# RWKV layer: products of the identity with ones on TensorE in stages in which it has no work of its own

## The chip, the cores and the metric

The kernel runs on one core of a Trainium2 chip. The metric is the device time of one execution in microseconds (us). The kernel before took 3256.72 us (median of three runs, 3252.83 to 3258.34).

## The reference

The program is a chain of five transformer blocks on 256 tokens of width 1024, all in f32: four blocks, each a SwiGLU layer, a mixer and a second SwiGLU layer, with a root-mean-square norm before and after each part, and then a hybrid attention block with its own SwiGLU layers. The mixers of the four blocks are windowed attention, gated linear attention, RWKV-7 time mixing and windowed attention again. The change touches only the RWKV mixer of the third block:

```python
xx = jnp.pad(x, ((0, 0), (1, 0), (0, 0)))[:, :-1] - x          # shift by one token
xr, xw, xk, xv, xa, xg = (x + xx * mu[i] for i in range(6))     # six blends
r, k, v = xr @ w_rkv[0], xk @ w_rkv[1], xv @ w_rkv[2]           # 1024 x 1024 each
w = -softplus(-(w0 + tanh(xw @ w1) @ w2)) - 0.5                 # low rank, 64
a = sigmoid(a0 + (xa @ a1) @ a2)                                # low rank, 64
g = sigmoid(xg @ g1) @ g2                                       # low rank, 160
...                                                             # kk normed per head; the state recurrence
y = (group norm of the heads + bonus) * g
out = y @ w_o
```

The recurrence over the 256 tokens is computed in chunks of 128 with products of 128x128 blocks ("core" below). The result of the whole program is the hidden state of 256 tokens by 1024.

## The kernel before

**Stages and barriers.** The program is a list of stages, and each engine runs its own part of each stage (TensorE in `def _(pe)`, lines 939 to 949; ScalarE and VectorE likewise). At the end of a stage an engine drains, raises its semaphore `done`, and waits for the `done` of the two others (`barrier`, lines 227 to 232); `passes` lets some engines go on without that wait at a few seams, but at none of the RWKV layer's own stages. So a stage of this layer is over when the last of TensorE, ScalarE and VectorE is through with it.

**Weights.** SyncE loads weight chunks into four slots `raw`. ScalarE rounds a chunk to `high` (line 303), VectorE forms the rest `low` (line 307), and TensorE multiplies in three products per term: high by high, high by low, low by high (line 520), with operands of type fp32r. A chunk of 256 columns is 48 products of 256 columns. `high` and `low` have two buffers each.

**The RWKV layer**, in the order of its stages (`rwkv`, list at line 2083):

- the crossing (`cross`, not turned, so TensorE has no part in it): the norm after the FFN, the residual, and the norm before the mixer, on VectorE and ScalarE;
- a stage of 16 transposes (`turn_pe`, line 1622), copied out by ScalarE (line 1629);
- the shift (`shift_dve`, lines 1641 to 1643), which also makes the first blend (lines 1636 and 1637); VectorE alone;
- six times (r, k, v, w, a, g): a blend stage, in which ScalarE rounds the blend to its high part (line 1649) and VectorE forms the low part (line 1656), and a projection. At the start of the projection VectorE first makes the next blend (2.29 us twice) and then the low part of the next chunk. The projections of r, k and v have four chunks of 256 columns, those of w and a one of 128 and that of g one of 256;
- the low-rank products (`lora_pe`, 16 products of 64 rows by 256 columns, line 1707), their sigmoids on ScalarE, the sums over the head (`kk_pe`, line 1729) beside a scan on VectorE, and the norm (`norm_act`, `spread_dve`);
- the preparation: `prep_pe` (eight products of 16 rows by 256 columns, line 1747) waits for VectorE's reciprocal, VectorE waits for it and then has some 10 us more of work; ScalarE computes exponentials;
- the bonus products (`bonus_pe`, 16 products of two columns, line 1772), and the scaling on VectorE (lines 1802 to 1805);
- the core: eight pairs of heads, products of 128x128 with masks on VectorE and copies on ScalarE between them, first the products of 64 rows at lines 1838 to 1840, then chains of lines 1849, 1860 and 1862;
- the means of the groups (`mean_dve`, `after_step`), VectorE alone; then `g_pe` (eight products of 512 columns, half with 128 rows and half with 32, lines 2021 and 2022) beside VectorE's `affine_dve`; then the gate (`gate_dve`), VectorE alone;
- 16 transposes (line 726) and the output projection (line 520).

`ident` (128x128) and `ones` (128x128) are f32 tiles that GpSimd writes once at the start. `gate_bank[1]` is the first half of the PSUM tile `pair_bank1`, one bank.

Of the kernel before, what the change touches and what calls it, by code (L numbers as in the profile page):

```python
# [11 lines left out]
P = 128  # L12
# [12 lines left out]
ARRIVAL = 64  # L25
CH = 256
UNROLL = 4
LOOPS = (FB - 2) // UNROLL - 1
MIX = 15518


class Stage:


    def __init__(self, kind, gain=None, norm=False, scale=1.0, bias=None, chunks=(), feature_major=False, dest=None,
                 evac=None, by=None, beside=None, loads=(), gate=None, up=None, down=None, kb=KB, src=None,
                 items=0, max_blocks=0, setup=None, post=None, pre=None, turn=False, pe=None, act=None, dve=None,
                 columns=None, beside_pe=None, beside_act=None, beside_dve=None, beside_sp=None, x=None, x_wait=None):
        self.kind, self.loads, self.setup = kind, list(loads), setup
        self.gain, self.norm, self.scale, self.bias = gain, norm, scale, bias  # L40
        self.chunks, self.feature_major, self.dest = chunks, feature_major, dest
        self.evac, self.by, self.beside = evac, by, beside
        self.gate, self.up, self.down = gate, up, down
        self.post, self.pre, self.turn = post, pre, turn
        self.kb, self.src = kb, src
        self.items, self.max_blocks = items, max_blocks
        self.pe, self.act, self.dve = pe, act, dve
        self.columns = columns
        self.beside_pe, self.beside_act, self.beside_dve, self.beside_sp = beside_pe, beside_act, beside_dve, beside_sp
        self.x, self.x_wait = x, x_wait  # L50
        self.units = FB + 1 if kind == "ffn" else len(chunks)


# [37 lines left out]
def build(nc, io, out, stages):  # L91
# [7 lines left out]
    count = {}  # L99
# [7 lines left out]
    crossings = [st for st in stages if st.kind == "cross"]  # L107
# [31 lines left out]
    with ctx:  # L139
        def sb(name, shape, dt=F32):  # L140
            return ctx.enter_context(nc.sbuf_tensor(name, shape, dt))
# [11 lines left out]
        gain = [sb(f"gain{i}", [P, D]) for i in range(2)]  # L153
# [5 lines left out]
        ident = sb("ident", [P, P])  # L159
        ones = sb("ones", [P, P])  # L160
# [12 lines left out]
        gate_bank = [b[:, 0:512] for b in pair_bank]  # L173
# [53 lines left out]
        def barrier(eng, me, s):  # L227

            eng.drain().then_inc(done[me], 1)  # L229
            for e in ("pe", "act", "dve"):  # L230
                if e != me and not passes(me, s):
                    eng.wait_ge(done[e], s + 1)

        def passes(me, s):

            st, then = stages[s], stages[s + 1] if s + 1 < len(stages) else None
            if then is None or "load" in (st.kind, then.kind):
                return False
            if tile_early(then):
                return True  # L240
            if me == "pe" and then.kind == "proj" and then.x_wait is not None:
                return True
            return me == "pe" and st.kind == "cross" and st.turn and then.kind in ("ffn", "proj")
# [54 lines left out]
        def split_high(act, u, w, turn=0, lo=0, count=1):  # L298

            act.wait_ge(arrived[u % RAW], ARRIVAL * (u // RAW + 1) + ARRIVAL * turn)  # L300
            if u >= SPLIT:
                act.wait_ge(weights_used, u - SPLIT + 1 + UNROLL * turn)
            nc.scalar.activation(high[u % SPLIT][:, lo:w], raw[u % RAW][:, lo:w], ACT.Copy).then_inc(high_ready, count)  # L303

        def split_low(dve, u, w, turn=0, lo=0, count=1):
            dve.wait_ge(high_ready, u + 1 + UNROLL * turn)
            nc.vector.tensor_tensor(low[u % SPLIT][:, lo:w], raw[u % RAW][:, lo:w],  # L307
                                    high[u % SPLIT][:, lo:w].bitcast(F32), ALU.subtract).then_inc(weights_split, count)
# [18 lines left out]
        def load_unit(sp, u, parts, turn=0):  # L327
            if u >= RAW or not isinstance(turn, int):
                sp.wait_ge(weights_split, u - RAW + 1 + UNROLL * turn)
            for n, (dst, src) in enumerate(parts):  # L330
# [23 lines left out]
        def ffn_pe(pe, st):  # L354
            def unit(q, turn=0):
# [5 lines left out]
                else:  # L361
                    pe.wait_ge(weights_split, u + 1 + UNROLL * turn)
                if q < FB:
                    if f + q >= 2:
                        pe.wait_ge(hidden_ready, f + q - 1 + UNROLL * turn)
                    for n in range(2):
# [28 lines left out]
            unit(1)  # L395
            with pe.Fori(0, LOOPS) as i:
                for k in range(UNROLL):
                    unit(2 + k, i)
            for q in range(2 + LOOPS * UNROLL, FB + 1):
                unit(q)  # L400

        def ffn_act(act, st):
# [18 lines left out]
            unit(1)  # L421
            with act.Fori(0, LOOPS) as i:
                for k in range(UNROLL):
                    unit(2 + k, i)
            for q in range(2 + LOOPS * UNROLL, FB + 1):
                unit(q)

        def ffn_dve(dve, st):
# [25 lines left out]
            unit(1)  # L454
            with dve.Fori(0, LOOPS) as i:
                for k in range(UNROLL):
                    unit(2 + k, i)
            for q in range(2 + LOOPS * UNROLL, FB + 1):
                unit(q)
# [259 lines left out]
        def turn_pe(pe, st):  # L719
            for x, (t, g) in enumerate(turn_fills(st)):  # L720
# [7 lines left out]
                                               ident[:, :])  # L728
                last.then_inc(turned, 1)

        def cross_pe(pe, st):
            for t in range(NT):
                pe.wait_ge(y_ready, st.pre0 + t + 1)
                for k in range(KB):
                    at = (k % 2) * SEQ + t * P
                    ins = nc.tensor.transpose(out_bank[k // 2][:, at:at + P], y[:, t, k * P:(k + 1) * P], ident[:, :])
                    if t == NT - 1 and k % 2 == 1:
                        ins.then_inc(x_turned, 1)
# [200 lines left out]
        @block.tensor  # L939
        def _(pe):  # L940
            pe.wait_ge(ident_ready, 4)
            for s, st in enumerate(stages):
                if st.kind in ("ffn", "proj", "turn", "attention"):
                    {"ffn": ffn_pe, "proj": proj_pe, "turn": turn_pe, "attention": att_pe}[st.kind](pe, st)
                elif st.kind == "cross" and st.turn:
                    cross_pe(pe, st)
                elif st.kind == "mixer" and st.pe:
                    st.pe(env, pe)
                barrier(pe, "pe", s)


# [318 lines left out]
    return loads, stages  # L1270


def step(pe=None, act=None, dve=None):

    return Stage("mixer", pe=pe, act=act, dve=dve)

# [286 lines left out]
def rwkv(io, pre_gain, post_gain):  # L1565
# [66 lines left out]
    def mixed(e):  # L1632
        return e.y[:, :, :].rearrange("p t d -> p (t d)").rearrange("p (k s) -> p k s", k=KB)
# [17 lines left out]
    def low_dve(n):  # L1651
        def dve_(e, dve):
            for half in range(2):
                k = slice(4 * half, 4 * half + 4)
                dve.wait_ge(e.named("blend_high"), 2 * n + half + 1)
                e.nc.vector.tensor_tensor(e.xl[:, k, :], mixed(e)[:, k, :], e.xh[:, k, :].bitcast(F32), ALU.subtract)
        return dve_
# [32 lines left out]
    def beside(n):  # L1690
        return lambda e, dve: blend(e, dve, ORDER[n + 1]) if n + 1 < len(ORDER) else None

    inputs = []
    for n, i in enumerate(ORDER):
        inputs += [step(act=high_act, dve=low_dve(n)),
                   Stage("proj", chunks=chunks[i], feature_major=(i != 3), dest="gate", by="act", evac=evacs[i],
                         beside=beside(n), loads=[("halves", io["c_halves"])] if n == 0 else [])]

# [370 lines left out]
        return e.sq_scratch[:, 0:7 * P].rearrange("p (n s) -> p n s", n=7)  # L2069

    def after_step():
        s = step(dve=mean_dve)
        s.loads = [(g2a, io["rwkv_g2"][0, 0:P, :]), (lambda mix: g2b(mix, slice(0, 32)), io["rwkv_g2"][0, P:GR, :]),
                   (lnx_g, spread(io["rwkv_lnx_g"][0])), (lnx_b, spread(io["rwkv_lnx_b"][0]))]
        return s

    def both(*parts):
        def run(e, engine):
            for part in parts:
                part(e, engine)  # L2080
        return run

    stages = [Stage("pre", gain=pre_gain), step(turn_pe, turn_act), step(dve=shift_dve)] + inputs + [
              step(pe=both(lora_pe(0), lora_pe(1)), dve=kk_dve),
              step(act=both(lora_act(0, sw, w0), lora_act(1, af, a0), kk_act)),
              step(pe=kk_pe, dve=sum_dve), step(act=norm_act, dve=spread_dve), step(prep_pe, exp_act, prep_dve), step(pe=bonus_pe),
              step(dve=both(bonus_dve, scale_dve)),
              step(core_pe, core_act, core_dve), after_step(), step(g_pe, root_act, affine_dve), step(dve=gate_dve),
              Stage("turn", kb=KB, src=result),
              Stage("proj", chunks=columns(io["rwkv_w_o"][0], 0, D), feature_major=False, dest="out", evac=None),  # L2090
              Stage("post", gain=post_gain, norm=True, scale=1.0, bias=None)]
# [798 lines left out]
```

## Time and profile before

| | |
|---|---|
| median of three runs | 3256.72 us (3252.83 to 3258.34) |
| profiled execution | 3259.21 us, span 3257.4 us |
| granted TensorE clock, mean over the span | 0.941 |
| TensorE busy | 2929.2 us (90%) |
| VectorE busy | 1952.1 us (60%) |
| ScalarE busy | 1419.4 us (44%) |
| RWKV layer | about 1268 to 1814 us of the span |

The granted clock is a share of 2.4 GHz: 1.00 is that, 0.50 is 1.2 GHz, and a value between is a mean of the two over a stretch. Busy times of TensorE count an instruction from its start to its modelled end; matmuls overlap. In a row of the trace a shape such as 128*128 128x512 is rows and columns of the stationary operand and then the moving one. PE is TensorE, DVE VectorE, ACT ScalarE, SP SyncE.

### The profile page before, as it was taken

How to read it: one execution, taken by the hardware profiler on the slowest of the kernel's cores; microseconds unless marked ns; L12 is line 12 of the kernel's file. 1: busy time of each engine (PE TensorE's matmuls, PEld its weight loads, DVE VectorE, ACT ScalarE, POOL GpSimd, SP SyncE). 2: the span in 40 equal slices, each digit the busy share in tenths (PEclk: the TensorE clock that was granted, in tenths of full speed). 3: DMA queues.
4: the chain of work that ended last, by engine and by line, in shares of the span. 5: the costliest groups of instructions: out<-in, count | busy, mean ns of one | idle time of the engine just before them, and what ended most of it. 6: DMA issues, size and time to landing. Idle time of an engine off the chain costs nothing.

```text
span 3257.4 us, 43781 instructions
## 1 busy us (share of the span) xinstructions
PE 2929.2 (90%) x17484; PEld 2560.8 (79%) x17484; DVE 1952.1 (60%) x2341; ACT 1419.4 (44%) x1779; POOL 33.4 (1%) x19
## 2 busy tenths in 40 slices
PE   8987899999899997857886999998799999989998
PEld 6876787878788786847874887887688787988887
DVE  5665666666566666555555566666566664655565
ACT  4454545444444544431211445445444544444444
POOL 0000000000000000000000000000000000000000
PEclk9997999999899998968996999999899999999999
DMA  8643565644465663410000665654365564652663
GB/s 245 195 125 94 178 193 162 195 131 149 134 193 166 196 196 105 138 39 1 1 1 22 183 191 162 194 172 123 115 191 179 171 190 135 198 161 97 192 184 95
DMA packets 625085, 471.49 MB, mean 145 GB/s; under 512 B 41441, under 2 KB 592737, under 8 KB 624948
## 3 DMA queue, kind: packets, MB, share of 16 engines
q1 hardware_dynamic: 620292, 460.01, 46.9%
q10 hardware_dynamic: 4656, 9.56, 0.9%
q8 instruction: 97, 1.59, 0.2%
q14 instruction: 40, 0.33, 0.0%
HBM read 466.63 MB, written 1.84 MB: 144 GB/s over the span
## 4 chain that ended last, share of the span: by engine, by line
PE 78%; DVE 12%; ACT 5%; issue 2%; DMA 1%; PEldq 1%; DVEq 1%; ACTq 0%; SPq 0%; PEld 0%
PE pair_bank L372 25%; PE pair_bank L373 13%; PE pair_bank L520 11%; PE out_banks L385 6%; PE out_banks L387 6%; PE out_banks L386 6%; PE out_banks L520 3%; DVE low L307 1%; DVE mix L2008 1%; ACT high L303 1%; PE pair_bank L1849 1%; PE pair_bank L1862 1%; PEldq L229 1%; PE pair_bank L1860 1%; DVE h L655 1%
## 5 line engine op out<-in xcount | busy, mean ns | idle before, releaser
L307 DVE TENSOR_TENSOR low<-raw,high 128x3072 fp32r<-128x3072 f32 (+2 forms) x328 | 935.2, 2851 | 769.3 <-ACT high L303 769.3
L372 PE MATMUL pair_bank<-x_parts,high 128*128 128x512 f32 x3520 | 1239.2, 394 | 10.9 <-DVE x_parts L703 8.4
L373 PE MATMUL pair_bank<-x_parts,low 128*128 128x256 f32 x3520 | 986.3, 280 | 0.0
L303 ACT ACTIVATE high<-raw 128x3072 fp32r<-128x3072 f32 (+2 forms) x328 | 774.4, 2361 | 340.4 <-PE out_banks L387 193.8
L372 PEld LDWEIGHTS pair_bank<-x_parts,high 128*128 128x128 f32 x3520 | 661.1, 188 | 167.0 <-issue 14.1
L373 PEld LDWEIGHTS pair_bank<-x_parts,low 128*128 128x128 f32 x3520 | 666.5, 189 | 9.4
L412 ACT ACTIVATE sq_scratch<-pair_bank 128x512 f32<-128x512 f32 x220 | 131.7, 599 | 583.0 <-PE pair_bank L373 583.0
L385 PE MATMUL out_banks<-high,hid_h 128*128 128x512 f32 x880 | 348.4, 396 | 4.0 <-DVE hid_l L448 4.0
L386 PE MATMUL out_banks<-low,hid_h 128*128 128x512 f32 x880 | 347.9, 395 | 0.0
L387 PE MATMUL out_banks<-high,hid_l 128*128 128x512 f32 x880 | 347.8, 395 | 0.0
L520 PE MATMUL pair_bank<-x_parts,high 128*128 128x256 f32 (+1 forms) x1232 | 242.1, 298 | 42.9 <-DVEq L229 30.4
L520 PE MATMUL pair_bank<-high,x_parts 128*128 128x256 f32 x1216 | 232.9, 289 | 10.9 <-DVEq L229 6.0
L520 PEld LDWEIGHTS pair_bank<-x_parts,high 128*128 128x128 f32 (+1 forms) x1232 | 204.5, 204 | 48.3 <-issue 40.6
L520 PEld LDWEIGHTS pair_bank<-high,x_parts 128*128 128x128 f32 x1216 | 196.2, 195 | 13.5 <-issue 7.4
L385 PEld LDWEIGHTS out_banks<-high,hid_h 128*128 128x128 f32 x880 | 165.2, 188 | 47.2 <-issue 8.1
L387 PEld LDWEIGHTS out_banks<-high,hid_l 128*128 128x128 f32 x880 | 165.3, 188 | 39.6
L386 PEld LDWEIGHTS out_banks<-low,hid_h 128*128 128x128 f32 x880 | 165.3, 188 | 29.5
L520 PE MATMUL pair_bank<-x_parts,low 128*128 128x256 f32 (+1 forms) x616 | 181.8, 295 | 0.0
L520 PE MATMUL pair_bank<-low,x_parts 128*128 128x256 f32 x608 | 174.1, 286 | 0.0
L439 DVE TENSOR_TENSOR sq_scratch<-sq_scratch,pair_bank 128x512 f32<-128x512 f32 x220 | 151.1, 687 | 29.9 <-ACT sq_scratch L412 24.5
L414 ACT ACTIVATE silu<-sq_scratch 128x256 f32<-128x256 f32 x220 | 91.9, 418 | 175.9 <-DVE sq_scratch L439 175.8
L442 DVE TENSOR_TENSOR hidden<-silu,sq_scratch 128x256 f32<-128x256 f32 x220 | 93.5, 425 | 112.0 <-ACT silu L414 112.0
(348 smaller groups left out, 3080.7 us busy)
## 6 DMA issues: line engine op xcount, KB each, us to landing
raw<-in_ffn_w_in_dram SPq DMA_DIRECT2D x352, 512.0 KB
raw<-in_ffn_w_out_dram SPq DMA_DIRECT2D x176, 512.0 KB
raw<-in_ffn_w_dram SPq DMA_DIRECT2D x132, 512.0 KB
raw<-in_w_in_dram SPq DMA_DIRECT2D x32, 1024.0 KB
raw<-in_gla_w_in_dram SPq DMA_DIRECT2D x12, 1024.0 KB
raw<-in_rwkv_w_rkv_dram SPq DMA_DIRECT2D x12, 1024.0 KB
raw<-in_swa_w_qkv_dram SPq DMA_DIRECT2D x10, 1024.0 KB
raw<-in_swa_w_o_dram SPq DMA_DIRECT2D x8, 1024.0 KB
```

The costliest lines, as they stand in the source:

```text
L303: nc.scalar.activation(high[u % SPLIT][:, lo:w], raw[u % RAW][:, lo:w], ACT.Copy).then_inc(high_ready, count)
L307: nc.vector.tensor_tensor(low[u % SPLIT][:, lo:w], raw[u % RAW][:, lo:w], high[u % SPLIT][:, lo:w].bitcast(F32), ALU.subtract).then_inc(we ...
L372: nc.tensor.matmul(o, H[:, w], x_parts[:, k, :], start=(k == 0), stop=False)
L373: last = nc.tensor.matmul(o[:, 0:SEQ], L[:, w], xh[:, k, :], start=False, stop=(k == KB - 1))
L385: nc.tensor.matmul(o, hid_h[b][:, tok], H[:, w], start=(q == 1), stop=False)
L386: nc.tensor.matmul(o, hid_h[b][:, tok], L[:, w], start=False, stop=False)
L387: last = nc.tensor.matmul(o, hid_l[b][:, tok], H[:, w], start=False, stop=(q == FB))
L412: nc.scalar.activation(lows[:, :, :], halves[:, :, SEQ:2 * SEQ], ACT.Copy).then_inc(lows_copied, 1)
L414: nc.scalar.activation(silu[:, :], sums[:, 0, :], ACT.Silu).then_inc(silu_ready, 1)
L439: nc.vector.tensor_tensor(sums[:, :, :], lows[:, :, :], halves[:, :, 0:SEQ], ALU.add).then_inc(sums_ready, 1)
L442: nc.vector.tensor_tensor(hidden[:, :], silu[:, :], sums[:, 1, :], ALU.mult).then_inc(hidden_made, 1)
L520: last = nc.tensor.matmul(o, a, b, start=(j == 0), stop=(j == len(terms) - 1))
```

## The change

A helper `keep_warm(count)` on TensorE issues `count` products of `ident` with one column of `ones` repeated 512 times, into `gate_bank[1]`, each with `start` and `stop` set; nobody reads them. TensorE calls it with 22 in a crossing that isn't turned and isn't the last (the RWKV layer's is the only one), and at the end of its own part of each stage with that stage's `warm`, ahead of the barrier. The steps that get a `warm` are the shift (14), the six blends (6 each), the norm (4), the preparation (20), the scaling (17), the means (19) and the gate (14).

```diff
+WARM_TOKENS = 22
...
+        self.warm = 0
...
+        def keep_warm(count):
+
+            for _ in range(count):
+                nc.tensor.matmul(gate_bank[1][:, :], ident[:, :], ones[:, 0:1].to_broadcast([P, 512]), start=True, stop=True)
+
...
                 elif st.kind == "mixer" and st.pe:
                     st.pe(env, pe)
+                elif st.kind == "cross" and st is not crossings[-1]:
+                    keep_warm(WARM_TOKENS)
+                keep_warm(st.warm)
                 barrier(pe, "pe", s)
...
-def step(pe=None, act=None, dve=None):
-
-    return Stage("mixer", pe=pe, act=act, dve=dve)
+def step(pe=None, act=None, dve=None, warm=0):
+
+    st = Stage("mixer", pe=pe, act=act, dve=dve)
+    st.warm = warm
+    return st
...
-        inputs += [step(act=high_act, dve=low_dve(n)),
+        inputs += [step(act=high_act, dve=low_dve(n), warm=6),
...
-        s = step(dve=mean_dve)
+        s = step(dve=mean_dve, warm=19)
...
-    stages = [Stage("pre", gain=pre_gain), step(turn_pe, turn_act), step(dve=shift_dve)] + inputs + [
+    stages = [Stage("pre", gain=pre_gain), step(turn_pe, turn_act), step(dve=shift_dve, warm=14)] + inputs + [
...
-              step(pe=kk_pe, dve=sum_dve), step(act=norm_act, dve=spread_dve), step(prep_pe, exp_act, prep_dve), step(pe=bonus_pe),
-              step(dve=both(bonus_dve, scale_dve)),
-              step(core_pe, core_act, core_dve), after_step(), step(g_pe, root_act, affine_dve), step(dve=gate_dve),
+              step(pe=kk_pe, dve=sum_dve), step(act=norm_act, dve=spread_dve, warm=4), step(prep_pe, exp_act, prep_dve, warm=20), step(pe=bonus_pe),
+              step(dve=both(bonus_dve, scale_dve), warm=17),
+              step(core_pe, core_act, core_dve), after_step(), step(g_pe, root_act, affine_dve), step(dve=gate_dve, warm=14),
```

## Rows read from the trace of the kernel before

**Rows 1.** The page: the span, and the chain of waits by engine.

```profile
span 3257.4 us, 43781 instructions
...
PE 78%; DVE 12%; ACT 5%; issue 2%; DMA 1%; PEldq 1%; DVEq 1%; ACTq 0%; SPq 0%; PEld 0%
```

**Rows 2.** Windows without TensorE: length, busy (count) PE PEld DVE ACT POOL, clock, DMA.

```profile
1267.97:1278.31 10.34, 0.00 (x0) 0.03 (x1) 9.54 (x12) 5.61 (x12) 0.00 (x0) 0.68 0.30 101
...
1282.78:1289.95 7.17, 0.00 (x0) 0.00 (x0) 7.02 (x5) 0.00 (x0) 0.00 (x0) 0.67 0.00 0
1289.95:1293.67 3.72, 0.00 (x0) 0.03 (x1) 2.36 (x2) 2.00 (x2) 0.00 (x0) 0.50 0.00 0
...
1436.30:1437.30 1.00, 0.00 (x0) 0.00 (x0) 0.68 (x1) 0.92 (x2) 0.00 (x0) 1.00 0.00 0
...
1446.74:1457.60 10.86, 0.00 (x0) 0.00 (x0) 10.64 (x12) 1.58 (x7) 0.00 (x0) 0.50 0.00 0
...
1464.64:1473.90 9.26, 0.00 (x0) 0.02 (x1) 9.07 (x6) 0.00 (x0) 0.00 (x0) 0.50 0.00 0
...
1747.97:1757.88 9.91, 0.00 (x0) 0.01 (x1) 9.52 (x6) 0.04 (x1) 0.00 (x0) 0.50 0.55 172
...
1774.00:1781.76 7.76, 0.00 (x0) 0.00 (x0) 7.49 (x8) 0.00 (x0) 0.00 (x0) 0.50 0.00 0
```

**Rows 3.** Windows of the stages in which TensorE works, same columns.

```profile
1278.31:1282.78 4.47, 3.70 (x16) 2.97 (x16) 0.00 (x0) 2.39 (x4) 0.00 (x0) 0.61 0.39 118
...
1293.67:1319.28 25.61, 25.57 (x192) 25.37 (x192) 13.66 (x6) 9.10 (x7) 0.00 (x0) 0.90 0.43 141
...
1323.72:1349.62 25.90, 25.86 (x192) 25.66 (x192) 13.66 (x6) 9.08 (x7) 0.00 (x0) 0.89 0.37 123
...
1383.05:1388.95 5.90, 5.13 (x24) 4.93 (x24) 5.72 (x3) 2.71 (x3) 0.00 (x0) 0.61 0.00 0
...
1403.38:1412.20 8.82, 8.07 (x48) 7.87 (x48) 2.29 (x1) 3.81 (x4) 0.00 (x0) 0.73 0.47 138
...
1437.30:1446.74 9.44, 7.16 (x16) 5.14 (x16) 3.23 (x6) 9.36 (x29) 0.00 (x0) 0.58 0.00 0
...
1457.60:1464.64 7.04, 6.96 (x32) 6.90 (x32) 0.00 (x0) 0.00 (x0) 0.00 (x0) 0.50 0.01 2
...
1473.90:1486.60 12.70, 11.69 (x62) 11.41 (x63) 7.21 (x18) 0.77 (x2) 0.00 (x0) 0.50 0.00 1
...
1757.88:1774.00 16.12, 16.07 (x16) 3.99 (x16) 6.99 (x6) 1.47 (x2) 0.00 (x0) 0.50 0.00 0
...
1787.90:1813.90 26.00, 25.84 (x192) 25.67 (x192) 9.18 (x5) 9.16 (x8) 0.00 (x0) 0.89 0.60 181
```

**Rows 4.** Timeline of TensorE, 2978 to 2987 us: start, length, instruction.

```profile
2978.42 1.88 PE L2275 MATMUL pair_bank<-mix 128*128 128x512 f32 x4
```

**Rows 5.** Line 2275 by itself: shortest, median and longest duration in ns.

```profile
L2275 PE MATMUL pair_bank<-mix x16: 590/592/668, 2978.4 to 2997.1; 128*128 128x512 f32 x16
```

**Rows 6.** Windows at changes of the granted clock, columns as in rows 2.

```profile
1483.23:1486.64 3.41, 3.41 (x17) 3.41 (x17) 2.05 (x6) 0.60 (x2) 0.00 (x0) 0.50 0.00 0
1486.64:1490.05 3.41, 2.74 (x25) 2.55 (x24) 1.28 (x3) 0.77 (x2) 0.00 (x0) 1.00 0.02 5
...
1411.55:1414.96 3.41, 2.75 (x14) 2.40 (x15) 2.29 (x1) 0.58 (x2) 0.00 (x0) 1.00 0.29 76
1414.96:1422.10 7.14, 7.13 (x21) 5.29 (x19) 0.00 (x0) 0.00 (x0) 0.00 (x0) 0.50 0.00 0
...
1293.67:1298.90 5.23, 5.23 (x24) 5.23 (x25) 5.14 (x3) 1.91 (x1) 0.00 (x0) 0.50 0.27 88
1298.90:1319.28 20.38, 20.34 (x170) 20.14 (x168) 8.53 (x4) 7.19 (x6) 0.00 (x0) 1.00 0.47 155
```

**Rows 7.** Timeline of VectorE in the first projection.

```profile
1298.26 2.28 DVE L307 TENSOR_TENSOR low<-raw,high 128x2048 fp32r<-128x2048 f32 x1
```

## The prediction

> **What bounds the kernel now.** I read the page first: its chain of waits runs over TensorE for 78% of the span and over VectorE for 12% [rows 1]. The reader is to see there that TensorE sets the time nearly everywhere, so that its clock matters. Then I cut the RWKV layer (1268 to 1814 us) into its stages and asked for the busy time and the granted clock of each. Every stage ends in a barrier of TensorE, ScalarE and VectorE, so the time of a stage is that of its last engine. In thirteen stages or tails of stages TensorE does nothing (PE busy 0.00) while VectorE is busy nearly throughout: 10.34 us in the crossing, 7.17 in the shift, 3.72 in the first of the six blends (the other five lie within 0.05 of it, 22.48 in all), 1.00 in the norm, 10.86 in the tail of the preparation, 9.26 in the scaling, 9.91 in the means, 7.76 in the gate [rows 2]: together 10.34 + 7.17 + 22.48 + 1.00 + 10.86 + 9.26 + 9.91 + 7.76 = 78.8 us. These are the places of the added products, and these times are their cover. In the stages behind them TensorE works at a granted clock of 0.50 to 0.94, 0.5 being the level of 1.2 GHz [rows 3]. What the change can win is the part of those stages that lies on the path at 1.2 GHz; what it can lose is each product that reaches past its cover, because TensorE drains before it signals the barrier and all others then wait for it.
>
> **The price of one added product.** It is a 128x512 f32 product with 128 rows. The layer's gate projection (g_pe) has eight f32 products of this width, and the trace has 16 records for them: every f32 product is two records. At 1.2 GHz the eight take 16.07 us [rows 3], 2.0 us each. At 2.4 GHz the trace has 128x512 f32 records elsewhere (L2275): the four of one call span 1.88 us [rows 4] and one lasts 0.592 [rows 5], so one begins (1.88 - 0.59) / 3 = 0.429 us after the other and a product of two takes 0.857 us. The moving operand is one column of ones repeated; no row shows such a read, and as long as each column still passes through the array it costs the same. Bounds: 0.43 us (one record) and 2.0 us; I take 0.857, the row of the same shape at the higher level.
>
> The Trainium skill, in "TensorE: Matmul & The Clock Gate", section "Back-to-back issue gap", gives N/2.4 + 2.5 ns for a warm product, about 216 ns for 512 columns; by that the 146 products would be an estimate of 31.5 us and fit everywhere. The trace does not agree for f32: 429 ns a record and two records [rows 4, 5].
>
> **What is added, stage by stage.** 22 + 14 + 6x6 + 4 + 20 + 17 + 19 + 14 = 146 products; the last crossing and all stages with warm=0 get none. At 0.857 us they take 125.1 us, against 78.8 us of cover [rows 2]:
> - crossing: 22 x 0.857 = 18.9, 8.5 past its cover; shift: 12.0, 4.8 past it;
> - six blends: 5.14 each, 1.4 past it, 8.4 in all;
> - norm: 3.4, 2.4 past it; preparation: 17.1, 6.3 past it (they stand behind prep_pe, so the cover is only VectorE's tail); scaling: 14.6, 5.3;
> - means: 16.3, 6.4; gate: 12.0, 4.2.
>
> Sum 46.3 us, plus about 1 us for draining and signalling last in thirteen places. Nothing takes this up: VectorE's blend in a projection starts behind the same barrier, ScalarE and VectorE have nothing queued that may pass it, and the weights of the next chunk wait in their slots (no byte moves in the shift stage or the first blend, 0 GB/s [rows 2]).
>
> **Cold starts.** A row shows what raises the clock: from 1483.23 TensorE ran 128-row f32 products without a gap at 0.5, and from 1486.64 it had 1.0 [rows 6]; so the added products should hold and raise it. From a cold start the rise came after 5.23 us in the first projection [rows 6]. With 5.5 us I get 2.75 products at 2.0 us in place of 6.4 at 0.857, a cost of 3.1 us. The means begin cold for certain (the clock was 0.50 there, and the work before them is unchanged): 3.1. The preparation follows 16-row products at a clock that fell to a mean of 0.58 [rows 3]: I take 2. Scaling follows products of two columns: 1. Gate: 1.5. Blends behind the two low-rank projections, where TensorE waits for VectorE: 1. Together 8.6 (0 to 20).
>
> **What is won**, from [rows 3] unless said otherwise:
> - projections of r and k: 192 products at the warm step of 20.38 / 170 = 0.12 us [rows 6] are 23.0 us. But the low part of chunk 1 stands behind the blend on VectorE and ends at 1300.54, 6.87 us after the start [rows 7], where a warm chunk 0 ends after 5.76: 1.1 us stay. So 25.61 and 25.90 become 24.1: 1.5 + 1.8. v's projection begins warmer, and I leave it at nothing;
> - the two projections of one chunk (first shown): VectorE is busy 5.72 of 5.90 us: nothing;
> - g's chunk: 48 products, 5.76 instead of 8.07: 2.3;
> - the transposes, twice (first shown), 4.47 us: ScalarE's copies of 0.6 us stay: 1.2 each (0 to 1.9);
> - prep_pe, 7.16 us cold, would be 3.6 warm; 1.5 (0 to 3.6), since 16-row products did not hold the clock;
> - bonus products, 6.96 busy: halved 3.5, I take 2.8 (0 to 3.5);
> - the start of the core, 12.70 us at 0.50: at most 5.8 for its 11.69 us of TensorE, half of the chain is VectorE's; 3 (0 to 5.8);
> - g_pe: 16.12 at 0.50. All warm 6.9 of TensorE, beside 6.99 of VectorE: at most 9.0. I take 7 (4.7 to 9), see below;
> - output projection: 26.00 to 23.1: 2.9.
>
> The low-rank products (64 rows) I leave at nothing (1.5 either way): there the clock fell from 1.00 to 0.50 while TensorE was busy, 7.13 of 7.14 us [rows 6]. Sum won: 3.3 + 2.3 + 2.4 + 1.5 + 2.8 + 3 + 7 + 2.9 = 25.2 us.
>
> Rows also bear on how long the clock lasts in g_pe: TensorE was busy there for 16.07 of 16.12 us and never left 0.50 [rows 3]; half of its products have 32 rows. So I let it begin warm and fall again on the way. The Trainium skill, "TensorE: Matmul & The Clock Gate", "Part 1: The HAM clock gate", has the clock follow from how busy the engine has been; by that g_pe and prep_pe would stay warm. The trace contradicts it for these products.
>
> **Sum.** 46.3 + 1 + 8.6 - 25.2 = +30.7 us on the profiled execution, which took 3259.2 us (span 3257.4 [rows 1] and 1.8 around it): 3289.9. The median of the runs is 2.5 us lower, 3256.7: **3287 us**, 0.9% slower. Own range of this case: all gains at their bounds and no cold starts, 46.3 + 1 - (3.3 + 2.3 + 3.8 + 3.6 + 3.5 + 5.8 + 9.0 + 2.9) = +13; all 20 us of cold starts and the gains at the lower bounds that stand above, 46.3 + 1 + 20 - 13 = +54, with some 6 more for starts that I have not listed: 3270 to 3317.
>
> **Rivals.**
> 1. *The other side: one product is one record, 0.43 us.* Place: all eight kinds of stage; it decides below the price at which losses equal gains, (78.8 + 25.2 - 9.6) / 146 = 0.65 us (9.6 for draining and cold starts). For it: 22, 14, 20, 17, 19 and 14 products would then fit their covers (9.5 of 10.34, 6.0 of 7.17, 8.6 of 10.86, 7.3 of 9.26, 8.2 of 9.91, 6.0 of 7.76). Against it: every f32 product of the trace has two records [rows 3 to 5]. Past the cover stay 0.7 in the norm and some 1.4 in the means (cold start): 2 - 25.2 = -23, 3234 us.
> 2. *The identity products do not hold the clock*: mostly zeros in the array. Then 146 x 2.0 = 292 - 78.8 = +213 and no gain: 3470 us. For it: busy stretches at 0.50 (g_pe, low-rank) [rows 3, 6]; against it: the 128-row products that raised it [rows 6], and no row says that values matter.
> 3. *The clock stays high throughout*, prep_pe and g_pe too: 46.3 + 1 - 34.2 = +13, 3270 us. For it: nothing in the rows but that the engine now has hardly a pause.
> 4. *It evens out*: more is won in the 252 us of the core than its start, or the losses are smaller by the same amount: 3257. The core has a granted clock near full already, so little speaks for it.
>
> **How the numbers follow.** Chances: forecast 0.74, rival 1 0.12, rival 2 0.05, rival 3 0.06, rival 4 0.03. What a measurement of this kernel tells from no change is 0.2%, 6.5 us. Faster: rival 1 and a little of rival 4, 0.13. Same: the rest of rival 4 and the lowest edge of the forecast, 0.05. Slower: 0.82. The range, 3256 to 3318, leaves out rival 1 (0.12), rival 2 (0.05) and a tail above (0.03).
>
> **What would show it.** In the changed profile: 292 new records of 128x512 f32, 0.429 us apart where the clock is 1.0; barrier waits of VectorE and ScalarE that end on TensorE, some 8 us in the crossing and 1.4 in each blend; a clock of 1.0 from the crossing to the low-rank products; g_pe under 11 us. It is wrong if the products are 0.43 us or less each, if they run at 0.5 throughout, or if the transposes still begin 10.3 us after the FFN.

## The result, and the profile after

The changed kernel takes 3295.67 us (median of 4 runs, 3294.94 to 3296.66) against 3256.53 us before (4 runs, 3252.83 to 3258.34): +39.1 us, a ratio of 1.0122 [1.0104, 1.0139]. Forecast were 3287 us, 3256 to 3318. The profiled execution took 3296.27 us, 37.1 more than that of before (3259.2), and the work is the same apart from the 146 products.

The page after: TensorE's part of the chain of waits hardly moves (77 for 78%, [rows 1]), but its queue's own part (PEldq) doubles from 1 to 2%.

```profile
span 3294.5 us, 44365 instructions
...
PE 77%; DVE 11%; ACT 4%; issue 3%; PEldq 2%; PEld 1%; DMA 1%; ACTq 0%; SPq 0%; DVEq 0%
```

The added instructions by themselves, shortest, median and longest in ns: 292 records for 146 products.

```profile
L736 PE MATMUL pair_bank<-ones,ident x292: 592/592/1222, 1269.1 to 1817.5; 128*128 128x512 f32 x146
```

The timeline after, start and length, of TensorE and then VectorE at the end of the crossing. The 22 products (44 records) end at 1288.27, VectorE's own last instruction at 1279.11: 9.2 us in which everything waits for products that nobody reads. The eight transposes behind them take 1.07 us.

```profile
1269.07 19.20 PE L736 MATMUL pair_bank<-ones,ident 128*128 128x512 f32 x44 [1.41 <-DVEq L231]
1288.54 1.07 PE L1634 MATMUL pair_bank<-ident,y 128*128 128x128 f32 x8 [0.26 <-DVEq L231]
```

```profile
1278.36 0.75 DVE L674 TENSOR_SCALAR y<-y,rstd 128x1024 f32<-128x1024 f32 x1
```

The waits after in the layer's first stages (total us, times, longest) show the same from the other side: VectorE waits 2.1 us behind the first blend, ScalarE 12.5 us through the shift stage, both for TensorE's queue.

```profile
ACT x_parts L1661 <- PEq L231: 12.5, 1, 12.5
...
DVE y L1648 <- PEq L231: 2.1, 1, 2.1
```

In the chain of waits after (start, length, step) the second blend is all TensorE's queue, 5.29 us, and VectorE's first instruction of the next projection only follows it. Before, that stage lasted 3.76 us and was VectorE's and ScalarE's (the first blend, 3.72 us, is in [rows 2]).

```profile
1335.08 5.29 PEldq L231
1340.39 2.30 DVE y L1648
```

Windows after, columns as in [rows 2]; one window is one stage, in the order of the program.

```profile
1269.11:1288.54 19.43, 19.17 (x45) 8.23 (x45) 9.54 (x12) 5.52 (x12) 0.00 (x0) 1.00 0.17 55
1288.54:1291.77 3.23, 2.26 (x17) 1.71 (x17) 0.00 (x0) 2.17 (x4) 0.00 (x0) 1.00 0.54 164
1291.77:1304.12 12.35, 12.29 (x28) 5.18 (x28) 7.02 (x5) 0.01 (x1) 0.00 (x0) 1.00 0.00 0
...
1309.94:1334.97 25.03, 23.59 (x193) 23.19 (x193) 13.48 (x6) 9.70 (x8) 0.00 (x0) 1.00 0.47 149
1334.97:1340.57 5.60, 5.37 (x13) 2.15 (x13) 2.54 (x3) 2.18 (x3) 0.00 (x0) 1.00 0.50 172
...
1401.81:1407.53 5.72, 3.10 (x24) 2.90 (x24) 5.55 (x3) 2.55 (x4) 0.00 (x0) 0.97 0.00 0
1407.53:1414.71 7.18, 6.89 (x13) 2.87 (x13) 2.54 (x3) 2.18 (x3) 0.00 (x0) 0.79 0.44 147
...
1421.49:1430.21 8.72, 8.43 (x12) 3.32 (x13) 2.36 (x2) 2.18 (x3) 0.00 (x0) 0.65 0.35 120
1430.21:1436.96 6.75, 5.99 (x48) 5.79 (x48) 2.29 (x1) 3.66 (x4) 0.00 (x0) 1.00 0.19 52
...
1460.67:1467.81 7.14, 4.93 (x17) 3.62 (x17) 3.22 (x6) 7.14 (x25) 0.00 (x0) 0.82 0.00 0
1467.81:1487.57 19.76, 19.53 (x40) 8.22 (x41) 10.64 (x12) 2.52 (x10) 0.00 (x0) 0.89 0.00 0
1487.57:1491.33 3.76, 3.70 (x32) 3.62 (x32) 0.00 (x0) 0.00 (x0) 0.00 (x0) 1.00 0.00 0
...
1777.91:1796.91 19.00, 18.94 (x38) 8.01 (x38) 9.52 (x6) 1.28 (x1) 0.00 (x0) 0.88 0.29 90
1796.91:1805.61 8.70, 8.47 (x16) 2.36 (x16) 6.99 (x6) 0.23 (x1) 0.00 (x0) 1.00 0.00 0
1805.61:1818.33 12.72, 12.31 (x28) 5.26 (x29) 7.49 (x8) 0.00 (x0) 0.00 (x0) 1.00 0.01 1
1818.33:1823.31 4.98, 2.32 (x16) 1.69 (x17) 2.58 (x4) 2.29 (x5) 0.00 (x0) 1.00 0.00 0
1823.31:1849.34 26.03, 24.77 (x192) 24.57 (x192) 10.31 (x6) 9.15 (x8) 0.00 (x0) 0.93 0.65 196
```

Read it in pairs. In a stage that had no TensorE work (crossing 19.43, shift 12.35, blends 5.60, 7.18 and 8.72, preparation's tail 19.76, means 19.00, gate 12.72) PE is now busy to within some 0.4 us of the length, and VectorE's busy time is about what it was: TensorE sets the end. In the stages behind them the clock is mostly 1.00 and the time shorter: transposes 3.23 (4.47 before), g's chunk 6.75 (8.82), bonus products 3.76 (7.04), g_pe 8.70 (16.12) [rows 3].

Both traces cut at the same instructions give the balance. (This cut puts some edges elsewhere than rows 2 and 3, by up to 1.1 us.) The layer lasts 546.93 us before and 580.23 after:

| stage | before | after | change | forecast |
|---|---|---|---|---|
| crossing | 10.21 | 19.43 | +9.2 | +8.5 |
| shift | 7.21 | 12.35 | +5.1 | +4.8 |
| six blends | 22.08 | 38.49 | +16.4 | +9.4 |
| norm | 1.02 | 3.74 | +2.7 | +2.4 |
| preparation, tail | 10.89 | 19.76 | +8.9 | +8.3 |
| scaling | 9.25 | 16.99 | +7.7 | +6.3 |
| means | 9.88 | 19.00 | +9.1 | +9.5 |
| gate | 7.76 | 12.72 | +5.0 | +5.7 |
| drain and signal, all | | | in the above | +1.0 |
| *past the covers* | | | *+64.2* | *+55.9* |
| r, k, v projections | 78.36 | 75.10 | -3.3 | -3.3 |
| w and a, g's chunk | 21.80 | 19.24 | -2.6 | -2.3 |
| low-rank products, kk | 16.27 | 12.11 | -4.2 | 0 |
| transposes, twice | 10.62 | 8.21 | -2.4 | -2.4 |
| prep_pe | 9.40 | 7.14 | -2.3 | -1.5 |
| bonus products | 7.01 | 3.76 | -3.3 | -2.8 |
| core | 274.12 | 269.59 | -4.5 | -3.0 |
| g_pe | 16.11 | 8.70 | -7.4 | -7.0 |
| output projection | 27.09 | 26.02 | -1.1 | -2.9 |
| *won* | | | *-30.9* | *-25.2* |
| **layer** | **546.93** | **580.23** | **+33.3** | **+30.7** |

One stage of 7.86 us, the same in both, is left out; the forecast column has the cold starts in their stages. Outside the layer the two executions differ by +1.0 ahead and +2.8 behind, where no product was added.

### The profile page after: what moved, and what is told of

The parts are those of the page before. It is cut to its first block, busy times and chain, and to the rows that moved or that the text cites. A ratio compares the mean times of both kernels' runs of the same rounds, so it can differ in the third digit from the quotient of the medians.

```text
span 3294.5 us, 44365 instructions
## 1 busy us (share of the span) xinstructions
PE 3036.8 (92%) x17776; PEld 2593.9 (79%) x17776; DVE 1951.9 (59%) x2341; ACT 1419.3 (43%) x1779; POOL 33.4 (1%) x19
## 4 chain that ended last, share of the span: by engine, by line
PE 77%; DVE 11%; ACT 4%; issue 3%; PEldq 2%; PEld 1%; DMA 1%; ACTq 0%; SPq 0%; DVEq 0%
PE pair_bank L374 25%; PE pair_bank L375 13%; PE pair_bank L522 10%; PE out_banks L387 6%; PE out_banks L389 6%; PE out_banks L388 6%; PE out_banks L522 3%; PEldq L231 2%; DVE low L309 2%; DVE mix L2020 1%; ACT high L305 1%; PE pair_bank L1861 1%; PE pair_bank L736 1%; PE pair_bank L1874 1%; DVE h L657 1%
## 5 line engine op out<-in xcount | busy, mean ns | idle before, releaser
L522 PE MATMUL pair_bank<-x_parts,high 128*128 128x256 f32 (+1 forms) x1232 | 229.2, 288 | 15.2 <-DVE mix L1041 6.4
L522 PEld LDWEIGHTS pair_bank<-x_parts,high 128*128 128x128 f32 (+1 forms) x1232 | 193.7, 193 | 23.2 <-issue 14.4
```

What stands on the lines that cost most here:

```text
L522: last = nc.tensor.matmul(o, a, b, start=(j == 0), stop=(j == len(terms) - 1))
```

## The experiments

Warm and cold below are a granted clock of 1.00 and of 0.50. My theory (A): each product costs 0.857 us at 2.4 GHz because f32 takes two records; the loss is what reaches past VectorE's work, and the gain is the clock that the products hold. The rivals: (B) the losses are not the overhang but a cost of the products as such; the length of the product doesn't matter; or the clock doesn't depend on these products. The medians below are against runs of the kernel before on the same chip (3254.84 us, 17 runs, for the first four; 3254.63, 18 runs, for the last four). Differences in us are between medians. The ratios, with their 95% intervals, are estimated from all the runs and can differ from the ratio of two medians by some 0.1%.

**e1_half.** About half of each count, 72 products, which fit the covers.

```diff
-WARM_TOKENS = 22
+WARM_TOKENS = 11
...
     (shift 14 to 7, blends 6 to 3, norm 4 to 2, preparation 20 to 10, scaling 17 to 8, means 19 to 9, gate 14 to 7)
```

> Counts halved: 11, 7, 3, 2, 10, 8, 9, 7 (72 products). Theory A (products reach past their cover at 0.857 us each, and the work behind them gains from the clock): nearly all now end inside their cover; past it stay some 1 us each in norm, preparation and means, and the gains of about 30 us seen between the two traces stay: 3230 us (3222 to 3240). Theory B (the loss is a cost of each product wherever it stands, by slowing other engines or the clock): half of +39, 3276 us.

Measured 3243.49 us (3239.03 to 3246.11), ratio 0.9964 [0.9952, 0.9976]: faster than before by 11.4 us, where twice the products are slower by 39. The crossing, in the windows of this run, has its old length and its clock is 1.00:

```profile
1267.00:1277.20 10.20, 9.68 (x23) 4.05 (x24) 9.47 (x12) 5.45 (x12) 0.00 (x0) 1.00 0.31 103
```

So the loss is the overhang (what reaches past the cover) and not the products as such. The size is 13 us short of A's 3230, for two reasons. In the traces the layer is only 20.8 us shorter than before, where A had some 27: about 25.7 us are won and 4.9 lost, in places where even half of the products reach past the cover. And the two profiled executions lie apart from their medians: before's was 4.4 us above (3259.2 to 3254.8), this one 4.5 below.

**e2_before_lora and e3_after_lora.** The changed kernel cut in two: full counts only ahead of the low-rank products, or only behind them.

```diff
 e2: crossing 22, shift 14, blends 6 each; norm, preparation, scaling, means and gate 0
 e3: crossing, shift and blends 0; norm 4, preparation 20, scaling 17, means 19, gate 14
```

> Only the products of the crossing, the shift and the six blends, with their full counts (72 of the 146). Theory A, from the two traces: crossing +9.2, shift +5.2, blends +16.6, less 11.4 won in transposes, projections and low-rank products: +20, 3276 us. Theory B (cost by number): 72 / 146 of 39 = +19; it can't tell A from B by itself, only together with the other half.

> Only the products of norm, preparation, scaling, means and gate, with their full counts (74 of the 146). Theory A, from the two traces: +33.5 past the covers, less 20 won in preparation, bonus, core, g_pe, transposes and output projection: +13.5, 3270 us. Theory B: 74 / 146 of 39 = +20, 3276. If the two parts add up to less than +39, something outside the layer's stages is left.

Measured 3278.28 us, ratio 1.0073 [1.0058, 1.0089], +23.4; and 3271.65 us, ratio 1.0053 [1.0038, 1.0069], +16.8. Together +40.2 against +39.1 for the whole change: within the noise the parts add up. That alone doesn't tell A from B; their difference does, 6.6 us, where A had 6.5 and B -1. The stages with added products and those close behind them say the same. In e2 the crossing, shift and blends lose 30.7 and the stages among them win 7.0, which is +23.7. In e3 the five stages lose 34.1 and those behind them win 16.7, which is +17.4. The stages left out here (in e2 those from the low-rank products on, in e3 those up to the norm) differ from before's by up to 3.5 us; the largest of these differences is the next row.

e3 also bears on a row that the change seemed to explain. The low-rank products, which no added product precedes there, in the windows of e3:

```profile
1411.85:1418.33 6.48, 6.42 (x32) 5.32 (x32) 2.29 (x1) 0.00 (x1) 0.00 (x0) 1.00 0.23 56
```

6.48 us at 1.00, as after the change (6.48), against 9.94 in the profiled execution of before, where the clock fell on the way [rows 6]. In e7 below, with no product ahead of them either, they take 6.48 us too. So two of three executions without added products there don't have the fall, and 3.5 of the 30.9 us won can't be put down to the change.

**e4_one_record.** The same 146 products in the same places, with operands whose product is one record.

```diff
-nc.tensor.matmul(gate_bank[1][:, :], ident[:, :], ones[:, 0:1].to_broadcast([P, 512]), start=True, stop=True)
+nc.tensor.matmul(gate_bank[1][:, :], high[0][:, 0:P], high[0][:, P:P + 512], start=True, stop=True)
```

> All 146 products at their places, but each of fp32r operands (a 128x128 piece of a weight tile and 512 of its columns), so one record of about 0.23 us at 2.4 GHz instead of two of 0.43. Theory A: all end inside their covers, 3.5 us or more early in crossing, shift, preparation, scaling, means and gate; nothing is lost, and of the 30 us won a part goes again where the clock falls in the pause before the work: 3240 us (3227 to 3250). Theory B (cost by number): 3295 us. The values are dense here, so a clock that is higher or lower than with identity and ones would speak for values as a cause.

Measured 3247.80 us (3246.75 to 3254.73), ratio 0.9983 [0.9974, 0.9991]: 7.0 us faster, on A's side and off its size. The line by itself, the timeline of TensorE in the crossing, and the windows of the means and g_pe:

```profile
L736 PE MATMUL pair_bank<-high x146: 387/398/795, 1268.1 to 1768.5; 128*128 128x512 f32 x146
```

```profile
1268.08 5.27 PE L736 MATMUL pair_bank<-high 128*128 128x512 f32 x22 [1.41 <-DVEq L231]
1278.32 1.94 PE L1634 MATMUL pair_bank<-ident,y 128*128 128x128 f32 x8 [4.97 <-DVEq L231]
```

```profile
1739.02:1748.89 9.87, 6.96 (x20) 5.23 (x20) 9.52 (x6) 0.07 (x1) 0.00 (x0) 0.74 0.53 173
1748.89:1763.11 14.22, 14.16 (x16) 3.55 (x16) 6.99 (x7) 1.44 (x2) 0.00 (x0) 0.57 0.00 0
```

146 records, no overhang, no loss: the length of the f32 product, two records 0.43 us apart where this one is a single record of 0.24, is what made the change slower. (One of these products takes 5.27 / 22 = 0.24 us, less even than the 0.43 of my rival 1.) But 22 of them end 5 us ahead of the crossing's end, and the transposes behind run cold again, 1.94 us for 1.07. In the means the products leave 2.9 us idle, and g_pe then has 0.57 and 14.22 us. In two windows, g_pe begins at 1.00 and falls to 0.50 after 2.0 us, while TensorE is busy:

```profile
1748.89:1750.92 2.03, 2.03 (x4) 0.55 (x4) 2.02 (x2) 1.44 (x2) 0.00 (x0) 1.00 0.00 0
1750.92:1763.11 12.19, 12.13 (x13) 3.00 (x12) 4.97 (x6) 0.00 (x0) 0.00 (x0) 0.50 0.00 0
```

In these two places, what ends early gives the clock back.

**e5_fit.** The products of e4 with counts meant to reach to the end of each cover and not past it.

```diff
 crossing 40, shift 27, blends 12 (the last two 6), norm 1, preparation 38, scaling 34, means 26, gate 28
```

> One-record products (0.21 to 0.23 us at 2.4 GHz) with counts that fill each cover to within some 0.5 us: 40, 27, 12 (6 in the last two blends), 1, 38, 34, 26, 28. Theory A (only what reaches past the cover costs; a clock held to the end of the cover is what is won): no stage longer than before, and the gains of the halved kernel without its 4.9 us of losses (1.1 and 2.1 in the last two blends, 1.0 norm, 0.5 means, 0.2 scaling): 3238 us (3231 to 3244). Rival C (the pause does not matter, the gains are those of the same counts with one record): 3248 us, as that kernel.

Measured 3238.22 us (3231.79 to 3250.68), ratio 0.9952 [0.9934, 0.9969]. The timeline of the crossing and the windows of the means and g_pe:

```profile
1268.37 9.33 PE L736 MATMUL pair_bank<-high 128*128 128x512 f32 x40 [1.41 <-DVEq L231]
1278.62 1.07 PE L1634 MATMUL pair_bank<-ident,y 128*128 128x128 f32 x8 [0.92 <-DVEq L231]
```

```profile
1735.21:1745.10 9.89, 8.89 (x27) 6.81 (x27) 9.53 (x7) 0.09 (x1) 0.00 (x0) 0.70 0.54 172
1745.10:1753.61 8.51, 8.45 (x16) 2.31 (x16) 6.99 (x7) 1.43 (x2) 0.00 (x0) 1.00 0.00 0
```

The means end at the same length as in e4, with 1.0 in place of 2.9 us idle at their end, and g_pe takes 8.51 in place of 14.22 us; the transposes are warm again. Rival C's 3248 us lies outside the interval. In these stages it pays that the products last until shortly before the next stage begins. Not every early end costs: the projection of v takes 25.3 us in both kernels, though in e4 the products of its blend end 2.1 us ahead of it. One count was too high here: the scaling took 10.08 us, 0.8 more than before.

**e6_trim.** The products of the change (identity with ones), with counts cut to the covers, cold starts counted in.

```diff
 crossing 11, shift 7, blends 3 (the last two 1), norm 0, preparation 10, scaling 7, means 8, gate 7
```

> The halved kernel with identity and ones, and with fewer products where it still ran past the cover: 1 in the last two blends, none in the norm, 8 in the means, 7 in the scaling. Theory A: the 4.9 us of losses go: 3239 us (3233 to 3244). Rival (these stages lose their gains with the products): 3243 us, no change against the halved kernel.

Measured 3237.01 us (3233.81 to 3238.65), ratio 0.9942 [0.9928, 0.9957]: 17.6 us faster than before, where the change is 39.1 slower. It beats both kernels. Against e1 it gives up products only where those still reached past the cover (in e1: last two blends 1.1 and 2.1 us, norm 1.0, means 0.5, scaling 0.2). The preparation, at the count of e1, here reaches 0.6 us past its cover. Means and g_pe in its windows: the means have their old length, g_pe its warm one.

```profile
1735.10:1745.06 9.96, 9.90 (x16) 3.98 (x16) 9.52 (x6) 0.16 (x1) 0.00 (x0) 0.72 0.49 171
1745.06:1753.77 8.71, 8.47 (x16) 2.36 (x16) 7.00 (x7) 1.35 (x2) 0.00 (x0) 1.00 0.00 0
```

e5 and e6 have the same time within their intervals. Of what stands in the array, identity against a full matrix, no difference shows: both hold 1.00 in the crossing.

**e7_means_only.** Eight identity products in the means, none elsewhere.

> Products only in the means, 8 of them (two records each). In all traces with products there, g_pe takes 8.7 us instead of 16.1. If that is the largest single gain and the rest of the halved kernel's gain are many small ones: 3248 us (3245 to 3251), 7 below before. If g_pe's time is given back later (a wait in the output projection): 3255 us, no change.

Measured 3247.63 us (3243.29 to 3255.59), ratio 0.9980 [0.9970, 0.9990]: 7.0 us faster, close to the 7.6 that g_pe gains in its stage; it isn't given back later. ("In all traces" was not so: in e4 g_pe took 14.22 us.) The windows of means and g_pe:

```profile
1742.96:1752.85 9.89, 9.47 (x17) 3.88 (x17) 9.52 (x7) 0.09 (x1) 0.00 (x0) 0.76 0.50 172
1752.85:1761.36 8.51, 8.45 (x16) 2.31 (x16) 6.99 (x6) 1.43 (x2) 0.00 (x0) 1.00 0.00 0
```

Eight products in one place bring two fifths of all that e6 brings.

**e8_rows32.** Counts of e1, but each product with 32 rows instead of 128: as many columns.

```diff
+nc.tensor.matmul(gate_bank[1][:, :], ident[0:32, :], ones[0:32, 0:1].to_broadcast([32, 512]), start=True, stop=True)
```

> The halved kernel with products of 32 rows instead of 128 (a quarter of the identity, the same count and columns). If it is enough that TensorE is busy: as the halved kernel, 3243 us. If products of few rows neither hold nor raise the clock, as the low-rank products and a cold g_pe in the trace of before suggest: nothing is won, and the products run at 1.2 GHz (2.0 us each) past their covers, by some 8 us in the crossing, 7 in the shift, 2 in each blend, 9, 7, 8 and 6 in the later stages: about 3315 us (3290 to 3330).

Measured 3292.37 us (3287.13 to 3294.55), ratio 1.0108 [1.0090, 1.0126]. The windows of the crossing, the second blend, the means and g_pe:

```profile
1267.20:1284.97 17.77, 17.54 (x22) 6.37 (x23) 9.54 (x12) 5.53 (x12) 0.00 (x0) 0.54 0.18 59
...
1330.89:1334.57 3.68, 2.77 (x6) 0.98 (x7) 2.36 (x2) 2.02 (x3) 0.00 (x0) 0.87 0.71 244
...
1771.60:1787.32 15.72, 15.66 (x18) 5.74 (x18) 9.52 (x7) 1.29 (x2) 0.00 (x0) 0.50 0.35 108
1787.32:1803.62 16.30, 16.07 (x16) 3.99 (x16) 6.99 (x7) 0.23 (x1) 0.00 (x0) 0.50 0.00 0
```

Products of 32 rows keep TensorE busy for 17.54 of 17.77 us in the crossing and 15.66 of 15.72 in the means, and the clock is 0.54 and 0.50 there; g_pe gains nothing. With 128 rows and the same counts (e1) the crossing has 1.00 and lasts 10.20. So being busy is not enough; between these two runs only the rows differ. Nor do products of 32 rows hold the clock. In the second blend it is 0.87, as in before with TensorE idle (0.88, the first line below). At the end of the transposes the clock rose to 1.00, and it fell to 0.50 in the shift while TensorE was busy with these products (the other two lines, of this run):

```profile
1319.96:1323.72 3.76, 0.00 (x0) 0.03 (x1) 2.36 (x2) 2.02 (x3) 0.00 (x0) 0.88 0.71 237
```

```profile
1289.21:1292.62 3.41, 3.19 (x8) 1.47 (x9) 3.10 (x4) 0.14 (x1) 0.00 (x0) 1.00 0.00 0
1292.62:1298.72 6.10, 6.04 (x8) 1.86 (x6) 3.93 (x2) 0.00 (x1) 0.00 (x0) 0.50 0.00 0
```

The forecast of this run was too slow by 23 us for two reasons. I took all products as cold, but in the shift and the blends part of them ran at 1.00, and the second to fourth blends kept their 3.68 us. And I took 2.0 us for a cold one, the price of a cold product of g_pe; at 0.50 the added ones take 1.74 (9 in 15.66 us in the means).

## Why the prediction came out as it did

**The price** of 0.857 us held: 22 products in the crossing take 19.20 us, 0.87 each. It decides the sign: with products of 0.24 us in the same places the kernel is faster than before (e4). Rival 1 had the wrong price for these operands. Its break-even argument is borne out: at 0.24 us a product the same counts win 7.0 us (e4), and kernels that fill the covers win 16.4 and 17.6 (e5, e6) of the 23 that it had.

**The cover** held: every stage ends with VectorE's old work or with the last product, whichever is later. In e1 and e6 the stages whose products fit have their old lengths (10.20 us in the crossing), and in e2 and e3 it is the stages with added products that are longer, by 30.7 and 34.1 us.

**The mis-sized term: what stands past the cover**, +64.2 instead of +55.9. Most of the difference is in the blends, +16.4 for 9.4. The first four blends, at 1.00, last 5.6 to 5.8 us and not 6 x 0.857 = 5.14: some 0.45 us to begin, drain and signal in each, where I had set 1 us for all thirteen places. The other two, behind the two one-chunk projections, start cold (clocks 0.79 and 0.65) and lose 3.5 and 5.0 us, 1.6 and 3.1 more than a warm one; I had put 1 us for the cold start of both. The step that failed is this cold start: I saw that TensorE waits for VectorE in those projections (it is busy 3.10 of the 5.72 us ahead of the fifth blend) and priced what that does to the clock too low. The cold start of the means, the one certain from the rows, came out at 9.1 for 9.5.

**The gains** were right in place and close in size, 30.9 for 25.2. The projections, transposes, g's chunk, bonus and g_pe are within 0.6 us each. Of the 5.7 us difference 3.5 are the fall in the low-rank products that other executions without added products don't have (e3, e7), 1.5 the core. The core's number is not firm: its stage moved between +1.8 (e2, with no product near it) and -4.5 us among the runs. The output projection won 1.1 of 2.9 us, with the clock at 0.93. In e5 and e6, with transposes of the same length ahead of it, the clock there is 1.00 and it takes 24.51 us, 2.6 less than before; what makes the difference was not tried.

**The step that failed in its reason: g_pe.** I let it begin warm and fall on the way, because half of its products have 32 rows and it stayed at 0.50 while busy. It began warm and stayed at 1.00 for all of its 8.70 us. The runs have three cases of the same instructions: begun at 0.50 they stay there for 16.07 busy us (before, and e8); begun at 1.00, with products until shortly before, they stay at 1.00 (after, e5, e6, e7); begun at 1.00 behind 2.9 us without products, they fall after 2.0 us (e4). So what I forecast does happen, in another kernel. The Trainium skill, in "TensorE: Matmul & The Clock Gate", section "Part 1: The HAM clock gate", has the clock follow from how busy the engine has been. The warm g_pe fits that; the cold one, e4's and e8's crossing, busy nearly throughout at 0.50, 0.50 and 0.54, do not. What decides between the cases is not shown.

The total came out near by luck: two misreadings cancel. I had 6.9 us for TensorE in a g_pe at 1.00 throughout, from the price of other products, and 9.1 us for the one that falls. TensorE took 8.47 us, 1.06 a product and not 0.857. It also sets the end: the last VectorE instruction of the stage ends at 1803.94, the last product at 1805.55.

```profile
1802.72 1.22 DVE L2066 TENSOR_TENSOR y<-y,mix 128x1024 f32<-128x1024 f32 x1
...
1804.43 1.12 PE L2034 MATMUL out_banks<-mix,hidden 32*128 32x512 f32 x2
```

At 0.50 these products are dearer too (2.0 us, where the added ones take 1.74 in e8). Why is not shown.

**The size of the whole**: the errors have opposite signs, +8.3 past the cover and -5.7 won; the layer's +33.3 lies 2.6 above the forecast +30.7. That they nearly cancel is luck as well. The median lies 8 us above the forecast: 2.6 in the layer, 3.8 outside it, and 1.9 because I took the median 2.5 us below the profiled execution, where the change's is 0.6 below. The 3.8 us have no cause that I can show; among the other runs the program behind the layer differs by -1.7 to +5.4 us from before's, so I take it for scatter.

## What to carry to other kernels

Filling an idle TensorE to keep its clock pays only inside the time that another engine needs anyway: first price one filler in its real type, then count what fits, with the cold start in the count, and stop at the end of the cover; the same fillers at twice the number turned -0.4 into +1.2% here (e1 and the change). They should reach close to the end of the idle time (1.0 us short of it g_pe stayed warm, 2.9 us short it was cold for most of its time), and with 128 rows; 32 did not do. Look first for the one stage that is TensorE's and cold: eight products ahead of g_pe gave 0.2% of a possible 0.6.

## What the runs showed of the hardware

- Products of 32 rows and 512 columns neither raised nor held the granted clock though TensorE was busy nearly without a break (0.54 and 0.50 in e8's crossing and means). The same products with 128 rows held it (1.00 in e1's crossing) and raised it (in e6's means it began at 0.50, its mean is 0.72, and g_pe behind it has 1.00).
- g_pe, half of whose products have 32 rows, was seen at 0.50 from end to end (16.1 us), at 1.00 from end to end (8.5 to 8.7 us), and falling from 1.00 to 0.50 after 2.0 us while busy (e4, 14.2 us), with the same work of its own and other work ahead of it.
- No effect of the values showed: the identity, zeros but for the diagonal, holds 1.00 in the crossing as a weight matrix does (e6 and e5).
- A 128x512 product of f32 costs 0.87 us (two records), the same shape with `high` as operands 0.23 to 0.24 us (one record: 40 in 9.33 us), a quarter. For a filler this decides how finely the idle time can be filled.
- One execution's clock can fall where the next one's doesn't: 9.94 and 6.48 us for the same low-rank products with the same work ahead of them (before; e3 and e7). A pair of traces overstates or understates a gain by several us of this kind; the medians decide.
